# Moving the modulation rows of one stage behind the levels of another, and the gate rows into banks of the output products

## The edit

The parts in places 3 and 4 of the order change places: the gate of the first stage (0, 2) is now worked out before the shift of the second stage (1, 0). The steps of the gate are laid to pieces 12, 12, 13, 13, 16, 17, 17 and 18, where those of the part in that place were at 12, 13, 14, 14, 15, 15, 16 and 16. Its sum is made at piece 19 in banks 4 and 5 and read by VectorE right behind the last level; the first output product waits for that reading. The first four steps of the shift follow there, the others go to the pieces 23 to 26, its sum to piece 27; the part in that place had its steps at 20 to 23 in pairs. The steps' weight rows get two more places in SBUF and other times of loading.

```diff
--- before.py
+++ after.py
@@ -142,8 +142,11 @@
 }
 
 STAGES = list(FIRST)
-ADA_PARTS = [(0, 1), (0, 0), (1, 1), (1, 0), (0, 2), (2, 1), (2, 0), (1, 2), (3, 1), (3, 0), (2, 2), (3, 2)]
+ADA_PARTS = [(0, 1), (0, 0), (1, 1), (0, 2), (1, 0), (2, 1), (2, 0), (1, 2), (3, 1), (3, 0), (2, 2), (3, 2)]
 ROWS_LOADED = 12
+
+
+ADA_BEHIND_LEVELS = (32, 33, 34, 35)
 
 
 def ada_plan():
@@ -151,20 +154,22 @@
 
     step, total, end = {}, {}, {}
     at = 1
-    for p, rate in ((2, 1), (3, 2), (4, 2), (5, 1), (6, 1), (7, 1), (8, 1), (9, 1), (10, 1), (11, 1)):
+    for p in range(2, 12):
         n, part = ADA_PARTS[p]
         if p == 5:
             at = FIRST["ffn", 0] + 2
         if p == 10:
             at = FIRST["att"] + 2
-        offsets = (0, 1, 2, 2, 3, 3, 4, 4) if p == 3 else [k // rate for k in range(8)]
+        pieces = {3: (12, 12, 13, 13, 16, 17, 17, 18), 4: (22, 22, 22, 22, 23, 24, 25, 26)}.get(p, range(at, at + 8))
         for k in range(8):
-            step.setdefault(at + offsets[k], []).append(8 * p + k)
-        last = at + offsets[7]
-        if part == 2:
+            if 8 * p + k not in ADA_BEHIND_LEVELS:
+                step.setdefault(pieces[k], []).append(8 * p + k)
+        last = pieces[7]
+        if part == 2 and p != 3:
             last = max(last, FIRST[STAGES[n]] + ROWS_LOADED + 8)
         total[last + 1] = p
-        end[last + (3 if p < 5 else 4)] = p
+        if p != 3:
+            end[last + (3 if p < 5 else 4)] = p
         at = last + (4 if p < 5 else 5)
     return step, total, end
 
@@ -187,6 +192,7 @@
 
 
     piece = {x: n for n, xs in ADA_STEP.items() for x in xs}
+    piece.update((x, 22) for x in ADA_BEHIND_LEVELS)
     place, count, before, load = [], [], [], {}
     times, last = {}, {}
     for x in range(96):
@@ -194,8 +200,10 @@
             i = x
         elif x < 24:
             i = (0, 1, 11, 12, 17, 16, 15, 11)[x - 16]
+        elif x < 32:
+            i = (0, 1, 16, 15, 18, 19, 20, 21)[x % 8]
         elif x < 40:
-            i = (0, 1, 16, 15, 18, 19, 20, 21)[x % 8]
+            i = (0, 1, 18, 28, 29, 19, 20, 21)[x % 8]
         elif x < 80:
             i = (0, 1, 22, 23, 24, 25, 26, 27)[x % 8]
         else:
@@ -205,8 +213,8 @@
         count.append(times[i])
         before.append(last.get(i))
         if x >= 20:
-            early = piece[x] - (9 if 24 <= x < 28 else 3 if 28 <= x < 32 else 6)
-            if i >= 22:
+            early = piece[x] - (9 if 24 <= x < 28 else 3 if 28 <= x < 32 else 8 if 32 <= x < 40 else 6)
+            if 22 <= i < 28:
                 early = max(early, FIRST["ffn", 0])
             load.setdefault(max(early, piece.get(before[x], 0)), []).append(x)
         last[i] = x
@@ -388,7 +396,7 @@
         s_brow, s_btab, s_foxg, s_mlsg = (sig(f"s_{n}_landed") for n in ("brow", "btab", "foxg", "mlsg"))
         s_glu, s_out, s_gate, s_lnrow = (sig(f"s_{n}_landed") for n in ("glu", "out", "gaterow", "lnrow"))
         s_raw = [sig(f"s_raw{i}_landed") for i in range(NRAW + NFAR)]
-        s_ada = [sig(f"s_ada{i}_landed") for i in range(28)]
+        s_ada = [sig(f"s_ada{i}_landed") for i in range(30)]
         s_hi, s_lo, s_used = sig("s_hi_made"), sig("s_lo_made"), sig("s_piece_used")
         s_adastep = sig("s_ada_step")
         s_act, s_dve, s_pool = sig("s_act_step"), sig("s_dve_step"), sig("s_pool_step")
@@ -397,6 +405,11 @@
         s_gh, s_gl = sig("s_gh_made"), sig("s_gl_made")
         ring = Ring(0, [sig(f"s_bank{i}_filled").sem for i in range(4)], [sig(f"s_bank{i}_free").sem for i in range(4)])
         pring = Ring(6, [sig(f"s_bank{i}_filled").sem for i in (6, 7)], [sig(f"s_bank{i}_free").sem for i in (6, 7)])
+
+        gring = Ring(4, [sig(f"s_bank{i}_filled").sem for i in (4, 5)], [sig(f"s_bank{i}_free").sem for i in (4, 5)])
+
+        def ada_ring(p):
+            return pring if p < 2 else gring if p == 3 else ring
 
         def par(name, a0=0, n=None, p=P):
             at, w = PO[name]
@@ -476,6 +489,7 @@
         ada_at += [YH, AR[:, 13824:14848]]
         ada_at += [AR[:, x:x + 1024] for x in range(1024, 5120, 1024)]
         ada_at += [AR[:, x:x + 1024] for x in range(7168, 13312, 1024)]
+        ada_at += [AR[:, x:x + 1024] for x in (0, 5376)]
         accs = (ACC[:, :], AR[:, 1024:2048])
 
         tmp_at = {1: 15104, 3: 0}
@@ -619,7 +633,7 @@
             def ada_total(p):
                 n, part = ADA_PARTS[p]
                 acc = accs[p == 1]
-                u = use(("ada", p), 2 if part == 2 else 1, of=pring if p == 0 else ring)
+                u = use(("ada", p), 2 if part == 2 else 1, of=ada_ring(p))
                 e.wait_ge(s_adastep.sem, ada_count(8 * p + 7))
                 if part == 2:
                     for half in range(2):
@@ -868,6 +882,7 @@
                 mm(o[:, c + P:c + 256], hVt[:, 1, vh], Am[:, 2 * hd + 1, :], True, False)
                 t = mm(o[:, c + P:c + 256], hVt[:, 0, vh], A2[:, hd, :], False, True)
             t.then_inc(u.fill[0], 1)
+            e.wait_ge(*gring.uses["ada", 3].free)
             down(0, 1, True, False)
             u = use("ss")
             e.wait_ge(s_sqh.sem, 1)
@@ -1842,12 +1857,13 @@
 
             def ada_end(p):
                 n, part = ADA_PARTS[p]
-                u = (pring if p < 2 else ring).uses["ada", p]
+                u = ada_ring(p).uses["ada", p]
                 filled(u)
                 if part == 2:
                     e.wait_ge(s_gate.sem, 48 * (n + 1))
                     V.wait()
-                    V.frees(tt(RS[:, :], PSA[:, u.b * 512:u.b * 512 + 1024], RS[:, :], ALU.add), u)
+                    ps, o = (PSA if u.b < 4 else PSB), u.b % 4 * 512
+                    V.frees(tt(RS[:, :], ps[:, o:o + 1024], RS[:, :], ALU.add), u)
                     V.wait()
                     for half in range(2):
                         V(tt(quarter(RS, half), quarter(RS, half), post_row[half], ALU.mult))
@@ -2117,6 +2133,9 @@
                     else:
                         mask = cst("hm", (li - 1) * P, P).bitcast(I32)
                         V.frees(e.copy_predicated(dst, rep(mask, 4), v3(bank(u.b), 4)), u)
+            ada_end(3)
+            for x in ADA_BEHIND_LEVELS:
+                ada_step(x)
             ss, o = ring.uses["ss"], ring.uses["o"]
             v, y, t = (T2[0:4, 512 + 256 * i:768 + 256 * i] for i in range(3))
             filled(ss)
@@ -2718,8 +2737,10 @@
                     e.wait_ge(s_xl.sem, 8)
                 elif ADA_BEFORE[x] is not None:
                     e.wait_ge(s_adastep.sem, ada_count(ADA_BEFORE[x]))
-                elif 18 <= i < 22:
+                elif 18 <= i < 22 or i == 28:
                     e.wait_ge(s_dif.sem, 1)
+                elif i == 29:
+                    e.wait_ge(s_gh.sem, 1)
                 elif i >= 22:
                     e.wait_ge(s_y.sem, 4)
                 e.dma_start(ada_at[i], a["ada_w"][n // 2, n % 2][k * P:(k + 1) * P, part * 1024:(part + 1) * 1024]).then_inc(
```

## What the kernel has to compute

```python
def modulation(c, w, b):
    return jnp.split(jax.nn.silu(c) @ w + b, 3, axis=-1)

def sandwich(x, mod, g_pre, g_post, fn):
    shift, scale, gate = mod
    h = rms_norm(x, g_pre) * (1.0 + scale[:, None]) + shift[:, None]
    return x + gate[:, None] * rms_norm(fn(h), g_post)

def hgrn2_mixer(q_raw, f_raw, v_raw, g_raw, lb, out_gain):   # half of the first stage
    ...
    _, o = lax.scan(step, state0, (qc, kc, vc, bc))
    o = o.transpose(1, 0, 3, 2, 4).reshape(B, S, H, V)
    o = rms_norm(o, out_gain) * jax.nn.silu(g_raw.astype(jnp.float32).reshape(B, S, H, V))
```

## Baseline

| | before |
|---|---|
| median of 3 runs | 1562.39 us (1555.2 to 1567.23) |
| the profiled execution | 1560.1 us, span 1558.0 us |
| TensorE busy | 1475.1 us (95%) |
| VectorE busy | 1154.2 us (74%) |
| ScalarE busy | 812.8 us (52%) |
| chain that ended last | TensorE 77%, VectorE 9%, ScalarE 4% |
| 75 to 100 us: TensorE / VectorE busy | 18.75 / 20.89 us |
| 119 to 130 us: TensorE / VectorE busy | 9.81 / 10.52 us |
| 130 to 139 us: TensorE / VectorE busy | 6.25 / 7.79 us |

### One profiled run, no edit

The page is one execution under the profiler, slowest core; times in us unless marked ns, Lnnn a source line. Parts: engine busy times, 40 slices in busy tenths (PEclk is TensorE's granted clock), DMA queues, the critical chain, the costliest instruction groups (busy, mean ns, idle before and its releaser), DMA issues.

```text
span 1558.0 us, 25594 instructions
## 1 busy us (share of the span) xinstructions
PE 1475.1 (95%) x10156; PEld 1344.3 (86%) x10156; DVE 1154.2 (74%) x1737; ACT 812.8 (52%) x1177; POOL 1.2 (0%) x5
## 2 busy tenths in 40 slices
PE   6988999999999999999999899999989999999996
PEld 6977899999998979999978678899979997899895
DVE  4987776875856555698488867889968764888895
ACT  2531533434543345445675336887745544677873
POOL 0000000000000000000000000000000000000000
PEclk8999999999999999999999999999999999999998
DMA  9981689986665416565633126999915542589990
GB/s 376 313 288 60 232 302 320 333 284 189 217 182 172 148 41 196 168 190 174 195 96 114 62 102 223 346 336 369 352 44 149 165 135 80 195 330 350 344 368 35
DMA packets 184202, 333.94 MB, mean 214 GB/s; under 512 B 13308, under 2 KB 127508, under 8 KB 184084
## 3 DMA queue, kind: packets, MB, share of 16 engines
q1 hardware_dynamic: 184084, 332.31, 62.7%
HBM read 331.18 MB, written 1.09 MB: 213 GB/s over the span
## 4 chain that ended last, share of the span: by engine, by line
PE 77%; DVE 9%; ACT 4%; issue 2%; DMA 1%; ACTq 0%; DVEq 0%
PE PSA L600 15%; PE PSA L602 15%; PE PSA L601 15%; PE PSA L597 11%; PE PSB L600 6%; PE PSB L602 6%; PE PSB L601 6%; PE PSB L597 3%; DVE WL L1801 1%; DVE T L1801 1%; DMA WR<-ffn_w_in 1%; ACT WH L1324 1%; DVE AR L1801 1%; DVE ACC L1798 1%; ACT T L1314 1%
## 5 line engine op out<-in xcount | busy, mean ns | idle before, releaser
L1801 DVE TENSOR_TENSOR WL<-WR,WH 128x1024 fp32r<-128x1024 f32 x352 | 421.4, 1219 | 136.5 <-ACT WH L1324 136.1
L1324 ACT CAST WH<-WR 128x1024 fp32r<-128x1024 f32 x352 | 354.8, 1048 | 108.8 <-DMA WR<-hyb_w_in 42.1
L600 PE MATMUL PSA<-XH,WH 128*128 128x256 f32 x1312 | 376.3, 287 | 7.2 <-DVE AR L2185 2.5
L602 PE MATMUL PSA<-XH,WL 128*128 128x256 f32 x1312 | 371.8, 283 | 0.0
L601 PE MATMUL PSA<-XL,WH 128*128 128x256 f32 x1312 | 371.1, 283 | 0.0
L600 PEld LDWEIGHTS PSA<-XH,WH 128*128 128x128 f32 x1312 | 249.1, 190 | 11.6 <-issue 2.8
L601 PEld LDWEIGHTS PSA<-XL,WH 128*128 128x128 f32 x1312 | 249.3, 190 | 1.1 <-issue 0.5
L602 PEld LDWEIGHTS PSA<-XH,WL 128*128 128x128 f32 x1312 | 248.1, 189 | 0.0
L1801 DVE TENSOR_TENSOR WL<-AR,WH 128x1024 fp32r<-128x1024 f32 x152 | 178.4, 1219 | 22.2 <-ACT WH L1324 22.2
L600 PE MATMUL PSB<-WH,GH 128*128 128x512 f32 x448 | 181.2, 405 | 3.0 <-DVE GL L1801 3.0
L602 PE MATMUL PSB<-WH,GL 128*128 128x512 f32 x448 | 178.5, 398 | 0.0
(11 more groups left out here) (260 smaller groups left out, 2295.8 us busy)
## 6 DMA issues: line engine op xcount, KB each, us to landing
WR<-ffn_w_in SPq DMA_DIRECT2D x88, 512.0 KB, 4.3
AR<-ada_w SPq DMA_DIRECT2D x58, 512.0 KB, 8.3
AR<-moe_w_down SPq DMA_DIRECT2D x56, 512.0 KB, 6.5
AR<-moe_w_gate SPq DMA_DIRECT2D x48, 512.0 KB, 6.1
AR<-moe_w_up SPq DMA_DIRECT2D x48, 512.0 KB, 6.2
WR<-ffn_w_out SPq DMA_DIRECT2D x44, 512.0 KB, 4.3
WR<-att_w_qkv SPq DMA_DIRECT2D x36, 512.0 KB, 5.0
AD<-ada_w SPq DMA_DIRECT2D x34, 512.0 KB, 5.6
```

Of the source, the lines that this page charges most:

```text
L600: e.matmul(o, lh, rh, start=start, stop=False, skip_group_check=True)
L602: return e.matmul(o, ll, rh, start=False, stop=stop, skip_group_check=True)
L1324: A(e.copy(hi_slot(m), raw_slot(m)), s_hi)
L1801: return e.tensor_tensor(o, i, j, op)
```

## On the chip

Run time stayed within half a per cent, down by 0.42%.

| | before | changed |
|---|---|---|
| median | 1560.87 us (20 runs) | 1557.08 us (20 runs) |
| lowest run | 1555.2 us | 1549.01 us |
| ratio | | 0.9958, 95% interval [0.9943, 0.9974] |
| profiled execution | 1560.1 us, span 1558.0, clock 0.980 | 1558.96 us, span 1557.0, clock 0.977 |

By the ratio the change made the kernel 0.42% faster, 6.6 us of 1560.87; the two medians lie 3.8 us apart. A second set of runs on another chip gave 0.9957 [0.9927, 0.9987] and medians 5.9 us apart. One slow execution of the kernel before took 1825.65 us; it is out of the ratio.

A forecast was written before the change was run, and what follows sets the result against it. In the first stage TensorE waits for VectorE's steps, then is held by its own pieces, last level and filler; 1.5 (levels) + 1.3 (cross product) + 1.3 (gate sum) - 0.7: about 3.5 us faster, 1559.0 us, range 1551 to 1566.

The forecast's parts named there:

- the gate's sum: First stage: moving this 1.3 us sum from the output products to the levels is a wash; 1.3 us gone from the end.
- The third level: First stage's scan: six steps ahead cut to one; only about 1.5 us counted from TensorE's 7.7 us wait.
- The late piece: Weight piece needed at the third level lands late, so only about 1.5 us of the 7.7 us counts.
- three steps come back before the next two levels: Scan behind the third level: the change puts two steps ahead of the next level and one ahead of that.
- The last levels: Last three levels lose six steps: following products start about 1.5 us earlier for the last, 1.3 us behind it, 2.8 together.
- the shift's sum: End of the first stage: a small total comes there, costing about 0.7 us.
- Steps ahead of the normalised rows: First stage, steps at the later pieces: they delay the normalised rows by about 1 us.
- The rival: Steps between scan and normalised rows hold up the fifth output product by 5 us or more; about 1565 us; no separate chance.
- the gate rows and the four steps: VectorE behind the last level: this work, some 7 us, fits where it idles 7.51 us.

## Review

### Why the prediction was right, and what its sum had wrong

The forecast was about 3.5 us faster, from 1562.39 to 1559.0 us, within 1551 to 1566 and within 1% of before. Measured were 1557.08 us and a ratio of 0.9958 [0.9943, 0.9974]. The direction and the range held, and so did the mechanism, that TensorE waits for VectorE's steps. The gain is 6.6 us by the ratio and 3.8 us by the medians. That the second lies near 3.5 is luck: several terms of the sum were wrong, and their errors partly cancel.

**Main cause.** TensorE waited at the levels of the scan for VectorE, which did modulation steps of 1.28 us first, and the change moved these steps. Counted from the first level, TensorE reaches the scan's output product (behind the last level and the cross product) at 47.3 and 48.6 us in two profiles of the changed kernel and at 54.6 and 54.7 us in two of the kernel before, 6.0 to 7.4 us earlier. With both sets of steps put back, their loads with them and all else of the change kept, it was 53.7 us and the kernel's time was that of the kernel before (ratio 1.0004 [0.997, 1.0037]). So 5.1 to 6.3 us are the steps' places, and 1.0 us is left for the gate's sum in other banks and the later reading of it. At the end of the stage the steps' places are worth 3.4 to 6.2 us, most of it from the gate steps: the stage ended at 86.8 us with both sets put back and at 82.6 us with the shift steps alone put back.

**The third level: the term that was too small.** The prediction counted only about 1.5 us of the 7.7 us there, since the weight piece needed would land late. That step failed. The late piece was not needed for that level: the changed kernel made the three low halves ahead of it in one run of 3.48 us at 89.05, with no wait, and the low half of the late piece only at 96.90, behind VectorE's work for the level. The third level started 6.6 us sooner. With the gate steps alone put back, the wait was 7.67 us again and the product behind the last level started 2.3 to 3.6 us later than in the changed kernel. The other part of the 6.6 us is what the prediction said: three steps come back before the next two levels, and TensorE idles 3.1 us there. And the sum itself lost a term: the text names 1.5 us for the third level and 1.5 us for the last one, but adds 1.5 only once. With both, its own numbers give 4.9 us and not 3.4.

**The last levels: about right where they stand.** Predicted were 1.5 us for the last level and 1.3 us for the one behind it. With the shift steps alone put back, TensorE idled 1.85 us before the cross product and the product behind it started 1.0 to 2.3 us later. In the changed kernel no idle time is left there.

**The gate's sum: counted twice, and the sum that replaced it too small.** The prediction called the move of the gate's sum a wash and still added 1.3 us for it at the end. Against it stood 0.7 us for the shift's sum, which comes there instead. That one took 1.7 us (160.67 to 162.37 in the changed kernel). At the full clock the stretch from the first output product to the end of the stage took 28.9 us with the gate's sum in it (the kernel before with three more filler products) and 29.0 us with the shift's sum in it (the changed kernel with the shift steps put back). The exchange of the two gave nothing, where the prediction had 0.6 us.

**Steps ahead of the normalised rows: seen, too small, and left out of the sum.** The forecast named a delay of about 1 us and did not subtract it. From the first output product to the end of the stage the changed kernel took 30.6 and 32.1 us in two profiles and 29.0 us with the shift steps put back: the delay is 1.6 to 3.1 us. TensorE idled 0.34 or 1.87 us before the fifth output product, and behind the longer wait 1.5 us more went in slow products. This takes back much of what the shift steps' places gave at the last levels: counted from the first level, the stage ended at 82.6 us with these steps put back and at 80.6 and 83.4 us in the changed kernel. The rival by which this delay would grow to 5 us and turn the gain round did not happen: the gate rows and the four steps fitted into the idle time behind the last level.

**The next stage: not foreseen.** About 0.9 us is lost some 120 us behind the end of this stage, nearly all at a new wait of TensorE for a bank that ScalarE still reads. It stands in all five profiles with the gate's sum in its new banks and in none of the three without.

**The clock: not in the sum.** In both profiles of the kernel before the product behind the last level took about 4.5 us, with a granted clock of 0.60 in 139 to 143.3 us, a mixture of its two levels 1.2 and 2.4 GHz; in both of the changed kernel it took 2.92 us at 1.00, which is 2.4 GHz. That is 1.6 us of the 8.75 and 6.0 us by which the stage ends earlier in the two profiles. Why the clock fell there is open: it also fell with the shift steps back (4.30 us, after 1.85 us of idle time) but not with both sets back (2.92 us, after the same 1.85 us), and a run of the kernel before with three more filler products took 2.92 us.

Over whole executions the clock is the larger noise. A straight line through 98 of them (38 of the kernel before, 30 of the changed one, 30 of the three with steps put back; one slope, one height for each kernel) gives 11.3 us for each 0.01 of mean granted clock, with 1.2 us left over. At equal clock the changed kernel lies 3.8 us below the kernel before, gate steps back 2.1, shift steps back 2.6, both back 0.1. The mean clock itself rose from 0.9778 to 0.9806, which by the line is 3.2 us. The fit orders the kernels as the ends of the stage in the profiles do; that its clock part comes from the change is argued, not shown. The section on the clock gate in the Trainium skill's TensorE: Matmul & The Clock Gate (Part 1) says that the throttled rate is the default, that activity releases it, and that how much runs slow varies between runs with the phase at the kernel's start. The profiles agree that it varies between runs: the stretch from 540 to 560 us had 0.66 in one profile of the changed kernel and 1.00 in the other. What it varies with, no run here shows.

### What to carry to other kernels

When a side job is cut into steps and laid beside a chain in which two engines take turns, count the steps that lie ahead of each turn, not their sum: six before one turn cost 7.7 us of idle time, one, two and one before three turns cost 1.1, 3.1 and 0 us. Then follow the gain to the end of the stage: the shift steps' places gave 1.0 to 2.3 us at the last levels and took 1.6 to 3.1 us at the output products. Add up every term that the text names, and only once. Before discounting a gain for a late load, match the load to the operation by counting casts or low halves up to it. And where a single profile's span moves less than the stage that was changed, compare the stage from a landmark of its own, and look at the granted clock of the other stages before looking for a cost.

### What was not expected of the hardware

- Low clock can cost nothing. Products at 0.63 instead of 0.40 us in the fourth output piece of the changed kernel only filled the time in which TensorE would have idled for VectorE (0.34 instead of 1.87 us). The profile with that piece at the full clock was the slower one: 1.5 us of low clock followed behind its wait.
- The same kernel's low-clock stretches differ between executions: products of the attention stage ran at a granted clock of 0.50 to 0.57 in 540 to 555 us in one profile and at 1.00 in another. The 20 runs spread from 1549.01 to 1559.61 us, and the time goes with the mean granted clock: the three fastest had 0.986 and 0.987, the three slowest 0.977 to 0.979.
- A wait of 1.85 us before the same product went with a slow product (4.30 us) in one kernel and a fast one (2.92 us) in another.
